# A decoder layer with sparse experts: sums and copies of q and k on ScalarE, the causal mask on VectorE, and a set of modulation values formed late from weights loaded late

### What does this kernel compute?

```python
def reference(x, c, positions, w_ada, b_ada, norm1_g, w_in, conv_w, conv_b, ...):
    cos, sin = rope_tables(positions)
    c_act = jax.nn.silu(c)
    mod = (c_act @ w_ada[l] + b_ada[l])[:, None, :]
    shift1, scale1, gate1, shift2, scale2, gate2 = jnp.split(mod, 6, axis=-1)
    h = rms_norm(x, norm1_g[l]) * (1.0 + scale1) + shift1
    x = x + gate1 * mixer(h, cos, sin, w_in[l], ...)
    h = rms_norm(x, norm2_g[l]) * (1.0 + scale2) + shift2
    x = x + gate2 * moe(h, w_router[l], ...)

def mixer(h, ...):
    u = h @ w_in                      # (256, 7168): conv-GLU | q | k | v | gates
    y_conv = conformer_conv(u_conv, ...)          # GLU, causal conv of width 31, LayerNorm, swish, projection
    q = partial_rope(rms_norm(q.reshape(B, S, 8, 2, 64), q_norm_g), cos, sin)
    k = partial_rope(rms_norm(k.reshape(B, S, 8, 2, 64), k_norm_g), cos, sin)
    y_attn = diff_attention(q, k, v, ...) @ w_attn_out      # two causal softmaxes a head, subtracted
    g_conv, g_attn = jnp.split(jax.nn.sigmoid(g + b_gate), 2, axis=-1)
    return (g_conv * y_conv + g_attn * y_attn) @ w_o

def moe(h, ...):        # 32 experts, top 4 of each token
    for e in range(32):
        gu = t @ w_up[e] + b_up[e]                # 1024 x 2048
        act = glu * jax.nn.sigmoid(1.702 * glu) * (lin + 1.0)
        y = y + combine[:, e:e + 1] * (act @ w_down[e] + b_down[e])   # 1024 x 1024
```

### What does the change do?

The second modulation set ("ada 0") is loaded behind the attention projection's weights instead of ahead of q's and k's. VectorE forms its running products between the steps that mix the attention branch; TensorE sums them between the second and third group of `w_o`, its transposes follow the third, and its row goes from there to gate1 by the same copies as before. In q and k, ScalarE takes the squares with their sums, eight of 64 columns a group, and the scaled copies; VectorE keeps the reciprocal and the rotation. The convolution ends ahead of the heads, and the channel sums are additions of whole tiles. The mean's product is behind head 0, the variance's behind head 3. The mask is added by VectorE together with the maximum, and TensorE's mask product is gone. The expert chunks loaded ahead come in another order between the other loads.

```diff
-MEAN_AT, VAR_AT = 2, 4
+MEAN_AT, VAR_AT = 0, 3
...
-SLOT_ORDER = (HEAD_SLOT, 0, VALUE_SLOT, 1, ROW_SLOT, 2, 3, CONV_SLOT, GATE_SLOT, 4, 5, SMALL_SLOT)
+SLOT_ORDER = (HEAD_SLOT, VALUE_SLOT, 0, 1, 2, CONV_SLOT, GATE_SLOT, 3, 4, ROW_SLOT, 5, SMALL_SLOT)
...
-        ADA0 = [len(blocks), 0]
-        blocks += [ada_block(4 * NB, i) for i in range(4)]
+        ADA0 = [0, 0]
...
+        ADA0[0] = len(blocks)
+        blocks += [ada_block(4 * NB, i) for i in range(4)]
...
-        order += [("ada", 0)] + [("qk", i) for i in range(8)]
-        order += [("v", i) for i in range(4)] + [("mod2T", 0)] + [("qkT", i) for i in range(8)]
+        order += [("qk", i) for i in range(8)]
+        order += [("v", i) for i in range(4)] + [("qkT", i) for i in range(8)]
...
-        order += [(name, i) for name in ("y_attn", "w_o") for i in range(4)]
+        order += [("y_attn", i) for i in range(4)]
+        order += [("w_o", 0), ("w_o", 1), ("ada", 0), ("w_o", 2), ("mod2T", 0), ("w_o", 3)]
...
+                if n == WO0:
+                    full(sp, OT_USE + 3)
+                    load_chunk(0, 1)
+                    sp.wait_ge(*used[ADA0[0]])
+                    load_chunk(0, 2)
+                if n == WO0 + 1:
+                    sp.wait_ge(*used[ADA0[0] + 1])
+                    load_chunk(0, 3)
...
-            sp.wait_ge(*used[COUT0])
-            load_chunk(0, 1)
-            full(sp, OT_USE + 3)
-            load_chunk(0, 2)
-            sp.wait_ge(*used[COUT0 + 1])
-            load_chunk(0, 3)
+            sp.wait_ge(*used[ADA0[0] + 2])
+            load_chunk(0, 4)
+            full(sp, YA_USE + 3)
+            load_chunk(0, 5)
+            sp.wait_ge(mixed, 4)
+            load_chunk(1, 0)
+            sp.wait_ge(*used[ADA0[0] + 3])
+            load_chunk(1, 1)
+            sp.wait_ge(*used[WO0])
+            load_chunk(1, 2)
             sp.wait_ge(mod_ready, 16 * 12)
-            full(sp, M2T_USE[1])
+            for gi in range(2):
+                full(sp, M2T_USE[gi])
             sp.wait_ge(ebias_ready, 3 * PARTS)
-            load_chunk(0, 4)
-            sp.wait_ge(*used[AOUT0])
-            load_chunk(0, 5)
-            sp.wait_ge(*used[AOUT0 + 1])
-            load_chunk(1, 0)
-            full(sp, YA_USE + 3)
-            load_chunk(1, 1)
-            sp.wait_ge(mixed, 4)
-            load_chunk(1, 2)
-            for i in range(2):
-                sp.wait_ge(*used[WO0 + i])
-                load_chunk(1, 3 + i)
+            load_chunk(1, 3)
+            sp.wait_ge(*used[WO0 + 1])
+            load_chunk(1, 4)
...
             for i in range(8):
-                full(act_e, QK_USE + i)
+                use, tt, col = QK_USE + i, i % 2, NB * ((i // 2) % 2)
+                full(act_e, use)
+                for g in range(8):
+                    at = slice(HD * g, HD * g + HD)
+                    s.activation(qk_sq[:, at], bank(use)[:, at], ACT.Square, accum_out=qk_ss[:, 0, g:g + 1]).then_inc(qk_sum, 1)
+                act_e.wait_ge(qk_sum, 8 * (i + 1))
                 if i:
-                    act_e.wait_ge(qk_ready, 2 * i - 1)
-                s.activation(qk_sq, bank(QK_USE + i)[:, :], ACT.Square).then_inc(glu_sig, 1)
-                act_e.wait_ge(qk_ready, 2 * i + 1)
-                s.activation(qk_ss[:, 1, :], qk_ss[:, 0, :], ACT.Sqrt, scale=1.0 / HD, bias=eps[:]).then_inc(glu_sig, 1)
+                    freed(act_e, use - 1)
+                s.activation(qk_ss[:, 1, :], qk_ss[:, 0, :], ACT.Sqrt, scale=1.0 / HD, bias=eps[:]).then_inc(qk_rms, 1)
+                act_e.wait_ge(qk_rec, i + 1)
+                dst = (q_tok, k_tok)[i // 4]
+                for g in range(8):
+                    ins = s.activation(dst[:, tt, col + HD * g:col + HD * g + HD], bank(use)[:, HD * g:HD * g + HD], ACT.Copy,
+                                       scale=qk_ss[:, 1, g:g + 1])
+                ins.then_inc(bank_free[use % 4], 1)
...
-                bias = modrow2[:, 1, :] if gi else ada_bias[:, 1, :]
-                v.tensor_tensor(modrow2[:, gi, :], bank(use)[:, :], bias, ALU.add).then_inc(bank_free[use % 4], 1)
-
-            def mod_product(k):
-                w, seen = (blk(ADA0[1] + j // 2, 2)[:, j % 2, :] for j in (k, max(k - 1, 0)))
+                v.tensor_tensor(modrow2[:, gi, :], bank(use)[:, :], modrow2[:, gi, :], ALU.add).then_inc(bank_free[use % 4], 1)
...
-            ada_row(0)
...
-            between = ([(1, 8, 13)], [(1, 13, 18)], [(1, 18, 23)], [(1, 23, 28)], [(1, 28, TAPS), (2, 0, 2)],
-                       [(2, 2, 7)], [(2, 7, 12)], [(2, 12, 17)])
+            between = ([(1, 8, 15)], [(1, 15, 22)], [(1, 22, 29)], [(1, 29, TAPS), (2, 0, 5)],
+                       [(2, 5, 12)], [(2, 12, 19)], [(2, 19, 26)], [(2, 26, TAPS), (3, 0, 2)])
             for i in range(8):
                 use = QK_USE + i
                 tt, col, which = i % 2, NB * ((i // 2) % 2), i // 4
+                dve.wait_ge(qk_rms, i + 1)
+                v.reciprocal(qk_ss[:, 1, :], qk_ss[:, 1, :]).then_inc(qk_rec, 1)
+                for stretch in between[i]:
+                    conv(*stretch)
+                freed(dve, use)
                 dst = (q_tok, k_tok)[which][:, tt, col:col + NB].rearrange("p (g e) -> p g e", g=8)
-                dve.wait_ge(glu_sig, KD + 2 * i + 1)
-                v.tensor_reduce(qk_ss[:, 0, :], qk_sq.rearrange("p (g e) -> p g e", g=8), axis=AX,
-                                op=ALU.add).then_inc(qk_ready, 1)
-                dve.wait_ge(glu_sig, KD + 2 * i + 2)
-                step(v.reciprocal(qk_ss[:, 1, :], qk_ss[:, 1, :]))
-                v.tensor_tensor(dst, bank(use)[:, :].rearrange("p (g e) -> p g e", g=8),
-                                qk_ss[:, 1, :].unsqueeze(2).to_broadcast([P, 8, HD]), ALU.mult).then_inc(bank_free[use % 4], 1)
-                dve.wait_ge(bank_free[use % 4], use // 4 + 1)
                 x = dst[:, :, 0:ROT]
                 for j in range(2):
                     turn = turns[:, which, j, tt, :, :].rearrange("p h j -> p (h j)").unsqueeze(1).to_broadcast([P, 8, ROT])
@@ -998,19 +1010,22 @@
                     ins = v.tensor_tensor(dst[:, :, HALF * j:HALF * j + HALF], rot[:, 0, :, HALF * j:HALF * j + HALF],
                                           rot[:, 1, :, HALF - HALF * j:ROT - HALF * j], ALU.add)
                 ins.then_inc(qk_ready, 1)
-                for stretch in between[i]:
-                    conv(*stretch)
-            conv(2, 17, TAPS)
-            conv(3, 0, 11)
+            conv(3, 2, TAPS)
 
             def columns(gi, first):
                 return bank(M2T_USE[gi])[:, :].rearrange("p (h r q z) -> p q h r z", h=2, r=2, q=4)[:, first:first + 2, :, :, 0]
 
             by_chunk = mod2[:, :, :].rearrange("p m (i h r) -> p m i h r", i=2, h=2)
             gain = cols[:, 64:72].rearrange("p (r i h) -> p i h r", r=2, i=2)
-            full(dve, M2T_USE[0])
-            v.tensor_copy(by_chunk[:, 0, :, :, :], columns(0, 2)).then_inc(bank_free[M2T_USE[0] % 4], 1)
-            conv(3, 11, 21)
+
+            def sum_tiles(out_, of, tiles):
+
+                step(v.tensor_tensor(tiles[:, 0:4, :], of[:, 0:4, :], of[:, 4:8, :], ALU.add))
+                step(v.tensor_tensor(tiles[:, 0:2, :], tiles[:, 0:2, :], tiles[:, 2:4, :], ALU.add))
+                v.tensor_tensor(out_, tiles[:, 0, :], tiles[:, 1, :], ALU.add).then_inc(conv_sum, 1)
+
+            dve.wait_ge(conv_done, KD)
+            sum_tiles(ln_std[:], conv_acc, u_conv[:, :, 0:T])
...
-                        ins = v.tensor_reduce(smax[:, par, at:at + 1], PS[4 + 2 * par + part][:, a:b], axis=AX, op=ALU.max)
+                        sc = PS[4 + 2 * par + part][:, a:b]
+                        ins = v.tensor_tensor_reduce(sc, sc, maskb[:, a:b], 1.0, MASKED, ALU.add, ALU.max,
+                                                     smax[:, par, at:at + 1])
...
-                if h < 2:
-                    conv(3, (21, 27)[h], (27, TAPS)[h])
...
+            dve.wait_ge(gate_ready, 2)
+            for i in range(4):
+                use = YA_USE + i
+                full(dve, use)
+                m = gates[:, 2 * i:2 * i + 2, :]
+                ga = gates[:, KD + 2 * i:KD + 2 * i + 2, :]
+                v.tensor_tensor(ga, ga, bank(use)[:, :].rearrange("p (c t) -> p c t", t=T), ALU.mult).then_inc(bank_free[use % 4], 1)
+                freed(dve, use)
+                v.tensor_tensor(mixT[:, 2 * i:2 * i + 2, :], m, ga, ALU.add).then_inc(mixed, 1)
+                for k in (2 * i, 2 * i + 1):
+                    mod_product(0, k)
+            ada_row(0)
+
+            dve.wait_ge(mod_ready, 16 * 12)
+
+            def add_branch(tt, half):
+                use = WO_USE[2 * tt + half]
+                cs = slice(NB * half, NB * half + NB)
+                full(dve, use)
+                step(v.tensor_tensor(bank(use)[:, :], bank(use)[:, :], gate1[:, cs], ALU.mult))
```

(90 more changed lines are left out.)

3 lines of the change are left out of this document (removed).

### What does the profiler show before the change?

How to read it: one execution, slowest core, us unless ns; L and a number is a source line. 1 busy time by engine, 2 the same in 40 slices (tenths; PEclk the granted TensorE clock), 3 DMA queues, 4 the chain that set the end, 5 groups by cost and what they waited for, 6 DMA issues and landing times.

```text
span 1261.2 us, 23331 instructions
## 1 busy us (share of the span) xinstructions
PE 1079.8 (86%) x9898; PEld 527.8 (42%) x9898; DVE 417.5 (33%) x1122; ACT 221.1 (18%) x462; POOL 46.0 (4%) x74
## 2 busy tenths in 40 slices
PE   8999999999998766569998668979669696999995
PEld 5864468888442222124443223423224232444431
DVE  1489997762331111113222112312112121223221
ACT  2111133640220101001111001101002111112110
POOL 2000000451000000000000000000000000000000
PEclk9999999999998888889999879979889788999998
DMA  9999353499799999999999999999999999799997
GB/s 329 339 371 361 133 171 134 158 348 347 302 365 428 428 426 427 428 427 428 427 427 428 427 426 429 427 428 427 427 429 426 428 427 428 305 424 428 426 426 321
DMA packets 66491, 475.80 MB, mean 377 GB/s; under 512 B 6417, under 2 KB 20182, under 8 KB 39670
## 3 DMA queue, kind: packets, MB, share of 16 engines
q1 hardware_dynamic: 62676, 472.54, 91.4%
q10 hardware_dynamic: 3746, 2.21, 0.6%
HBM read 473.03 MB, written 1.05 MB: 376 GB/s over the span
## 4 chain that ended last, share of the span: by engine, by line
PE 47%; DMA 31%; SPq 16%; ACT 2%; DVE 2%; issue 1%; another core or an unknown queue 0%; ACTq 0%; DVEq 0%
DMA weights<-in_w_down 25%; SPq L467 15%; PE bank L1651 13%; PE bank L1681 7%; PE bank L1368 7%; PE bank L1361 7%; DMA weights<-in_w_up 4%; PE bank L1297 2%; PE bank L1520 2%; PE bank L1592 2%; DMA weights<-in_w_in 2%; PE bank L1579 2%; PE bank L1353 1%; PE bank L1599 1%; DMA weights<-in_w_ada 1%; ACT buf_d L815 1%
## 5 line engine op out<-in xcount | busy, mean ns | idle before, releaser
L1651 PE MATMUL bank<-weights,buf_d 128*32 128x512 f32 x3008 | 392.8, 669 | 124.7 <-DMA weights<-in_w_up 124.7
L1651 PEld LDWEIGHTS bank<-weights,buf_d 128*32 128x32 f32 x3008 | 96.5, 117 | 388.8 <-DMA weights<-in_w_up 193.0
L1681 PE MATMUL bank<-weights,buf_d 128*32 128x256 f32 x3008 | 185.5, 395 | 42.1 <-DMA weights<-in_w_down 39.2
L1238 DVE TENSOR_SCALAR u_conv<-bank 128x256 f32<-128x256 f32 x47 | 20.0, 425 | 449.2 <-PE bank L1651 449.2
L1681 PEld LDWEIGHTS bank<-weights,buf_d 128*32 128x32 f32 x3008 | 93.2, 113 | 119.1 <-DMA weights<-in_w_down 50.2
L811 ACT ACTIVATE u_conv<-u_conv 128x256 f32<-128x256 f32 x47 | 19.6, 416 | 696.9 <-DVE u_conv L1238 696.9
L917 DVE SCALAR_TENSOR_TENSOR weights<-u_conv,weights 128x256 f32<-128x256 f32 x240 | 97.8, 480 | 0.5
L1361 PE MATMUL bank<-weights,buf_d 128*128 128x512 f32 x192 | 82.7, 593 | 0.1
L1250 DVE TENSOR_TENSOR buf_d<-bank,u_conv 128x256 f32<-128x256 f32 x47 | 20.0, 425 | 187.4 <-PE bank L1681 187.4
L811 ACT ACT_TABLE_LOAD x47 | 60.3, 1283 | 1.4 <-issue 0.6
L1368 PE MATMUL bank<-buf_d,weights 128*128 128x256 f32 x256 | 58.1, 380 | 0.0
(11 more groups left out here) (276 smaller groups left out, 806.5 us busy)
## 6 DMA issues: line engine op xcount, KB each, us to landing
weights<-in_w_up SPq DMA_DIRECT2D x128, 2048.0 KB, 38.9
weights<-in_w_down SPq DMA_DIRECT2D x63, 2048.0 KB, 44.0
weights<-in_w_in SPq DMA_DIRECT2D x10, 2048.0 KB, 17.5
weights<-in_w_ada SPq DMA_DIRECT2D x8, 2048.0 KB, 13.2
weights<-in_w_ada SPq DMA_DIRECT2D x8, 1024.0 KB, 11.4
weights<-in_w_in SPq DMA_DIRECT2D x8, 512.0 KB, 9.2
weights<-in_w_in SPq DMA_DIRECT2D x4, 1024.0 KB, 13.9
weights<-in_w_conv_out SPq DMA_DIRECT2D x2, 2048.0 KB, 8.0
```

The costliest lines, as they stand in the source:

```text
L1651: ins = t.matmul(UP[SLOTS * g:SLOTS * g + SLOTS, :], xgT[:, r, SLOTS * j:SLOTS * j + SLOTS], up_group(w[:, r, :], g), start=False, stop=(j ...
L1681: ins = t.matmul(DOWN[rows, 0:T], actT[:, r, at:at + SLOTS], w[:, g, r, T * q:T * q + T], start=False, stop=(h == 1 and g == 1 and r == 1))
```

### How long did it take before?

| | us |
|---|---|
| median of 3 runs | 1262.33 |
| lowest and highest | 1262.19, 1263.87 |
| profiled execution, its own time | 1263.07 |
| profiled execution, its span | 1261.2 |

### What was expected?

The prediction took TensorE to bound the kernel up to about 351 us, then the expert weight stream at about 427 GB/s. A 15 us loss less a 3 us gain made it 12 us slower: 1274 us, between 1263 and 1284.

### Did it help?

| | before | changed |
|---|---|---|
| median, us | 1262.81 (4 runs) | 1279.93 (4 runs) |
| lowest to highest, us | 1262.19 to 1263.87 | 1278.78 to 1280.82 |
| span of the profiled execution, us | 1261.2 | 1278.7 |
| first product of the experts' loop, us | 350.99 | 368.33 |

What follows compares the result with a forecast made beforehand.

Steps and rivals of the forecast that it cites:

- The main cause: Output projection: the modulation row forms after its second group, then twelve copies must land; the projection ends 15 us later.
- Its landing times: Twelve small copies on ScalarE beside bulk loads: predicted to land 12.2 and 15.5 us after issue, as before.
- The term of the front: Before the output projection: 10 us saved on TensorE, of which less arrives; a gain of 3 us, at most 8.
- The fear: VectorE, nearly full from 60 to 200 us, must finish all taps and the channel sum before the first head's mean.
- The term of the tail: Output projection: waits for weights, late modulation row, copies and freed banks make it end 9 to 22 us later, say 15.
- The wait for the second block: Output projection: its second weight block loads only when the attention projection has ended, 0 to 3 us of wait.
- The rule used for the end: Experts' weight stream, about 427 GB/s: whatever shifts the start of the experts shifts the kernel's end by as much.

### Why the direction and the size came out, and which terms did not

The changed kernel takes 1279.9 us against 1262.8, inside the range of 1263 to 1284 that was forecast and 6 us above its centre of 1274. The main cause was named ahead: gate1 is ready too late. Its row is now formed inside the output projection, twelve small copies carry it to gate1 and gate2, and until they have landed both TensorE and the queue of the expert loads stand. With the copies freed from the late row, and everything else of the change kept, the kernel took 1261.0 us. So the wait for the late row and its copies is the whole loss of 17 us and about 2 us more.

**How the wait comes about.** The row of the moved set (the late row) is summed only behind the second of the four groups of the output projection, and the sum ends at 321 us. Its addition ends at 322.1 us, the twelve copies take 7.9 us to issue, and the last lands 13.9 us later, at 343.3 us. The fourth group needs PSUM banks that the first two branch additions free, so TensorE has only 1.1 us of transposes to do between 328.3 and 346.15 us. These steps are the ones that the prediction named. Its landing times, 12.2 and 15.5 us in the kernel before, were taken over for the new place and held (11.8 and 13.0 us).

**The term of the front was mis-sized.** The forecast was a gain of 3 us, at most 8, since VectorE was nearly full and had to end the convolution before the first mean. Measured are 10.5 us at the end of the attention projection: 7.1 us of modulation products, 0.5 us of their transposes and 8 times 0.33 us of mask products, 10.2 in sum. VectorE's last channel sum ends at 171.4 us, and TensorE wants it at 174.9 us. With about 80 us of taps in a stretch of 90 us there were 3 us to spare, where I had assumed a stall. The fear was not empty: with the second set left in its old place and the rest of the change made, TensorE did wait 2.6 us for VectorE in this stretch, and the kernel took 1263.7 us against 1263.3, no gain at all.

**The term of the tail was mis-sized the other way.** The forecast was that the output projection would end 15 us (9 to 22) later than before, the gain of the front left aside; measured are 27.8 us over before from the end of the attention projection to the end of the output projection. One part of the miss is in the forecast's own sum. Its terms were 14 us of products, 1.7 of sum and addition, 7.7 of issue, 12.2 to 15.5 of landing, 2.8 of branch additions and 6.9 of products, and over the 27.6 us of before they come to 17.7 to 21.0 us, with 0 to 3 us of wait for weights to be added. The 15 us that were entered are less than any of these sums.

The parts that were measured are 3.2 and 0.4 us of waits for the two blocks of weights, 3.1 us of slow clock in the first group, 1.0 us of sum, 17.9 us of gap and 1.9 us of slow clock in the fourth. The wait for the second block was in the forecast, the longer one for the first was not: that block was issued at 289.9 us, behind a wait on VectorE's products, and landed 12.8 us later. The clock was not in it either. The granted clock fell to 0.53 behind 3.2 us in which TensorE had nothing to do, and a group of 6.9 us took 9.97. The Trainium skill, TensorE: Matmul & The Clock Gate, section "What's actually happening", says that the array is passed half of the clock pulses when it has been idle; this case's trace agrees, with a granted clock of 0.53 and 0.55 behind the two gaps. A gap of a few us does not always have this cost: with the bulk loads held, the first group waited 3.1 us, and then ran at a granted clock of 1.00 and took 7.1 us.

That the net came out at 17 us, near the 12 of the forecast, is in part luck: the front was 7.5 us better than forecast and the tail 12.8 us worse.

**The rule used for the end was too simple.** The prediction took the end to move with the start of the experts' loop. In the changed kernel it does: the loop starts 17.3 us later and the span is 17.5 us longer. With the bulk loads held until the copies had landed, the copies took 2 us instead of 12 to 13, the loop began 9.1 us earlier, and the kernel took 1280.0 us all the same. In these kernels the end follows how many bytes have been loaded by the time that the stream runs steadily, near 400 us: 115.2 MB before, 108.0 MB in the changed kernel, 107.6 MB with the loads held, 116.4 MB with the copies early. Each MB is 2.3 us at 427 GB/s.

A late gate costs time because the loads stand still with it. The queue of the loads issues in order, and the place of the tenth expert chunk holds the late row until it has been copied and transposed, and the transposes wait for a bank that the first branch addition frees. So the queue waited 17.2 us and issued that chunk at 346.0 us (330.8 before), the eleventh behind the fourth group at 355.0 us (337.6) and the twelfth behind the router's result at 365.9 us (348.5). The DMA engines moved 232 GB/s from 340 to 380 us, where it was 350. The late loading of the moved set leaves the changed kernel 5.7 MB behind at 300 us already. With the copies early it was 5.1 MB behind there too, and made that up by 400 us. So the late row's cost is also that the loads cannot catch up; what it would cost with the set loaded at its old place was not run.

**What of the landing time is the bulk traffic.** Of the 13.9 us behind the last issue, 12 are the bulk loads beside it: with those held back it was 1.9 us. The Trainium skill, DMA: Bandwidth & Descriptors, section "Anatomy of one DMA — SWDGE (gpsimd) path", gives about 2.0 us as the fixed part of a transfer that GpSimd issues. The copies here go through ScalarE's queue, and their 1.9 and 2.0 us are close to it.

**The order of the weights' loads** is a smaller matter. With the first block issued ahead of the third expert chunk the kernel took 1276.3 us, 3.7 us less. The gap at the first group moved to the second, and the late row came no sooner; the copies landed 4.4 us earlier.

Still open is whether the whole change would gain if gate1 were ready in time with its own values. The 1261.0 us with the copies early, 2.3 us under the 1263.3 us of before, are what could be had from it with the rest as it is; a kernel that does it was not tried.

### What carries over to other kernels?

When a product is moved to a later place, follow its last consumer: here a row of 1 us in products fed twelve small copies, and the chain behind it left a gap of 18 us, as TensorE had only the 7 us of one group to do meanwhile. Ask also which loads wait for the place that the moved value sits in. Where a steady stream of loads ends the kernel, count the bytes loaded by a fixed time in both kernels; an earlier start of the loop is worth nothing if the loads stood still for it. And where TensorE is idle for some us, look at the granted clock behind it: here it cost 0 to 3.2 us a group on top of the gap.

### What did the runs show of the hardware?

- Copies of 32 and 64 KB within SBUF land 1.9 and 2.0 us (medians) behind their issue with no bulk loads beside them, and 13.0 and 11.8 us behind it in the changed kernel, where the DMA engines moved 372 GB/s from 322 to 340 us.
- Behind 3.2 us of idle time TensorE's granted clock was 0.53 for 7 us; behind 3.1 us of idle time at the same place, with the bulk loads held, it was 1.00 and the group took 7.1 us; behind 0.4 us of idle time, in the second group, the group took 7.1 us, as at full clock.
- On ScalarE, a square of 128x64 from PSUM with its sum takes 0.26 us and then 0.25 us for the reading of the sum; eight of them and eight scaled copies of 0.33 us, busy times overlapping, kept up with 6.9 us of products a group. ScalarE's groups there, by shape, 80 to 175 us (busy us, mean ns | idle):

```profile
L704 ACT ACTIVATE weights<-bank,weights 128x64 f32<-128x64 f32 x64 | 14.0, 330 | 19.9 <-DVE weights L999 19.9
L696 ACT ACTIVATE weights<-bank 128x64 f32<-128x64 f32 x64 | 13.4, 264 | 8.6 <-PE bank L1369 8.6
L696 ACT ACTIVATION_READ_ACCUMULATOR weights<-bank 128x1 f32 x64 | 13.2, 249 | 0.0
```
